# A 16-expert layer with its token blocks in the order of the experts, and each expert's weights loaded once

## The chip, the cores and the metric

The kernel runs on one core of a Trainium2 chip. TensorE (PE) multiplies matrices, VectorE (DVE) and ScalarE (ACT) do elementwise work, GpSimd (POOL) issues indirect transfers, SyncE (SP) issues plain ones; ACT issues some too. The metric is the device time of one execution in microseconds.

## The reference

A first block (two attention and feed-forward layers) is followed by a second block whose last part is a mixture of experts: 512 tokens of 1,024 features, 16 experts in 4 groups, two experts a token, hidden width 256.

```python
group_prob = softmax(ht @ w_group_router + group_bias); g_prob, g_idx = top_k(group_prob, 1)
in_group = expert logits of that group
e_val, e_loc = top_k(softmax(in_group), TOP_K)          # TOP_K = 2
weights = g_prob * e_val / sum(e_val)
a = einsum('td,edf->tef', ht, w_e_gate); u = einsum('td,edf->tef', ht, w_e_up)
out = (silu(a) * u * gates).reshape(t, -1) @ w_e_down.reshape(-1, d)
```

Only the two chosen experts of a token have a gate that isn't zero, so the kernel computes those alone.

## The kernel before

The mixture of experts runs in three parts, each a program block that all engines enter and leave together.

`route` computes each token's two experts and gives each of the 1,024 (token, expert) pairs a slot in a table of 23 blocks of 128 rows. Block e holds the first 128 tokens of expert e (e = 0 to 15); seven spill blocks hold what is over 128. DVE does this in a chain of small operations, and writes `spill_of`, the expert of each spill block.

`experts` first scatters the token rows into the table in device memory (eight indirect transfers on POOL), then works through the 23 blocks. A block needs its expert's weights: gate-up, 2 MiB in two halves (`moe_raw_gu`), and down, 1 MiB (`moe_raw_d`), each with two buffers that alternate by block. Every number is split into a high and a low part so that three fp32r products make one of fp32. The names: `moe_gu_hi`, `moe_d_hi`, `moe_xt_hi`, `moe_ht_hi` are the high parts, made by ACT's casts (of gate-up, down, the transposed tokens, the transposed hidden rows); `moe_gu_lo`, `moe_d_lo`, `moe_xt_lo`, `moe_ht_lo` the low parts, subtracted by DVE. ACT makes `moe_silu` and DVE `moe_hid` from the up product `moe_up_ps`; `moe_down_ps` holds the down product in two halves of 512 columns, of which ACT copies one and DVE the other into a row buffer (the copies named `moe_rows<-moe_down_ps`), which ACT then stores to `moe_out`.

The order within an engine is written out by hand, in a loop over blocks that prepares block b+1 while PE multiplies block b. In `x_hi`, `w_hi(b, h)`, `h_hi`, `down_hi`, `gate` (ACT), `x_lo`, `w_lo(b, h)`, `h_lo`, `down_lo`, `gated` (DVE), h is the half of the gate-up weights. PE takes, per block, `x_turn(b+1)`, `up(b, 0)`, `h_turn(b-1)`, `up(b, 1)`, `down(b-1)`. SP loads weights two blocks ahead; in its loop over b it waits for `gu_lo_done` of block b-2 before the gate-up halves and for `d_lo_done` of block b-2 before the down weights. ACT waits for the transfers themselves (`gu_in`, `d_in`). Weights of blocks 0 and 1 are loaded during the routing.

`combine` gathers each token's two result rows, weighs and adds them, and stores the output.

Of the kernel before, what the change touches and what calls it, by code (L numbers as in the profile page):

```python
# [20 lines left out]
F32 = mybir.dt.float32  # L21
# [47 lines left out]
SLOTS = BLOCKS * P  # L69

# [2155 lines left out]
class ExpertWeights:  # L2226


    def __init__(self, core, w, ctx):
        self.w = w  # L2230
        self.gu = [core.sb(f"moe_raw_gu{s}", [P, KD, 2 * HID], ctx=ctx) for s in range(2)]
        self.down = [core.sb(f"moe_raw_d{s}", [P, HB, D], ctx=ctx) for s in range(2)]
# [19 lines left out]
def route(core, w, hi, lo, share, slot, spill_of):  # L2252
# [4 lines left out]
    with ExitStack() as st:  # L2257
# [12 lines left out]
        spill_f = core.sb("route_spill_f", [1, SPILLS, EXPERTS], ctx=st)  # L2270
        spill_n = core.sb("route_spill_n", [1, SPILLS], ctx=st)
# [19 lines left out]
        with nc.Block() as block:  # L2291
# [40 lines left out]
            def _(dve):  # L2332
# [54 lines left out]
                more, upto, spill = (extra[:, n] for n in range(3))  # L2387
# [529 lines left out]
```

## Time and profile before

| | us |
|---|---|
| median of three runs (2405.3 to 2410.84) | 2410.56 |
| the profiled execution | 2403.36 |
| its span | 2401.6 |
| PE busy | 2096.2 (87%) |
| DVE busy | 1252.7 (52%) |
| ACT busy | 847.9 (35%) |

Shares over the span mix stages with different limits. The routing's last operations end at about 2102 us, the expert blocks run from there to about 2371 us, the rest is `combine`. The rows further down are of those stretches; all times in them count from the span's start.

### The profile page before, as it was taken

How to read it: one execution, taken by the hardware profiler on the slowest of the kernel's cores; microseconds unless marked ns; L12 is line 12 of the kernel's file. 1: busy time of each engine (PE TensorE's matmuls, PEld its weight loads, DVE VectorE, ACT ScalarE, POOL GpSimd, SP SyncE). 2: the span in 40 equal slices, each digit the busy share in tenths (PEclk: the TensorE clock that was granted, in tenths of full speed). 3: DMA queues.
4: the chain of work that ended last, by engine and by line, in shares of the span. 5: the costliest groups of instructions: out<-in, count | busy, mean ns of one | idle time of the engine just before them, and what ended most of it. 6: DMA issues, size and time to landing. Idle time of an engine off the chain costs nothing. (4 is left out here: it accounts for less than half of the span.)

```text
span 2401.6 us, 30205 instructions
## 1 busy us (share of the span) xinstructions
PE 2096.2 (87%) x11466; PEld 1769.4 (74%) x11466; DVE 1252.7 (52%) x2348; ACT 847.9 (35%) x1381; POOL 500.3 (21%) x342
## 2 busy tenths in 40 slices
PE   6988899799999699798979999988799999459994
PEld 6788677688888588776758888867787878347773
DVE  3676453544443547835454444438952232358895
ACT  3434332422221245333332221214334351147772
POOL 2653320000000136433100000004353334010001
PEclk9999888899999799888879999998899999679997
DMA  3111100512220121110033212106545531269995
GB/s 137 53 54 36 36 1 1 188 71 92 105 105 18 59 71 54 36 36 18 1 124 121 83 75 105 70 8 178 80 123 170 173 105 36 115 256 399 402 412 211
DMA packets 60623, 265.11 MB, mean 110 GB/s; under 512 B 15568, under 2 KB 20304, under 8 KB 36048
## 3 DMA queue, kind: packets, MB, share of 16 engines
q1 hardware_dynamic: 51568, 230.91, 27.7%
q10 hardware_dynamic: 6624, 24.12, 2.6%
q0 software_dynamic: 2304, 8.39, 0.9%
q8 instruction: 80, 1.31, 0.2%
q14 instruction: 47, 0.39, 0.1%
HBM read 240.36 MB, written 35.09 MB: 115 GB/s over the span
## 5 line engine op out<-in xcount | busy, mean ns | idle before, releaser
L415 PE MATMUL ffn_up<-f_hi,ffn_gu_hi 128*128 128x512 f32 x704 | 275.9, 392 | 15.2 <-DVE ffn_gu_lo L386 12.4
L415 PE MATMUL ffn_up<-f_lo,ffn_gu_hi 128*128 128x512 f32 x704 | 275.2, 391 | 0.0
L415 PE MATMUL ffn_up<-f_hi,ffn_gu_lo 128*128 128x512 f32 x704 | 275.0, 391 | 0.0
L1028 PE MATMUL fill_ps<-mix_whi,h_hi 128*128 128x256 f32 (+1 forms) x704 | 214.6, 305 | 15.3 <-DVE mix_wlo L914 8.3
L1028 PE MATMUL fill_ps<-mix_whi,h_lo 128*128 128x256 f32 (+1 forms) x704 | 205.2, 291 | 0.0
L1028 PE MATMUL fill_ps<-mix_wlo,h_hi 128*128 128x256 f32 (+1 forms) x704 | 205.0, 291 | 0.0
L369 DVE TENSOR_TENSOR ffn_silu<-ffn_silu,ffn_up 128x512 f32<-128x512 f32 x44 | 30.3, 688 | 292.9 <-ACT ffn_silu L341 292.9
L415 PEld LDWEIGHTS ffn_up<-f_hi,ffn_gu_hi 128*128 128x128 f32 x704 | 133.1, 189 | 44.0 <-DVE ffn_gu_lo L386 12.9
L1028 PEld LDWEIGHTS fill_ps<-mix_whi,h_hi 128*128 128x128 f32 x704 | 141.7, 201 | 29.3 <-issue 9.2
L381 DVE TENSOR_TENSOR x<-ffn_down,x 128x512 f32<-128x512 f32 x176 | 119.7, 690 | 80.5 <-PE ffn_down L430 79.7
L1485 POOL TENSOR_TENSOR w_lo<-two_raw,w_hi 128x1024 fp32r<-128x1024 f32 x48 | 123.9, 2596 | 168.6 <-ACT w_hi L1568 168.6
L1108 PEld LDWEIGHTS o_ps<-values,prob_t 128*128 128x128 f32 x800 | 119.0, 214 | 54.1 <-DVE prob_t L896 42.5
L1108 PE MATMUL o_ps<-values,prob_t 128*128 128x64 f32 x800 | 123.4, 291 | 38.3 <-DVE prob_t L896 34.8
L616 POOL TENSOR_TENSOR mix_wlo<-mix_raw,mix_whi 128x1024 fp32r<-128x1024 f32 x56 | 141.2, 2531 | 70.0 <-ACT mix_whi L675 60.2
L415 PEld LDWEIGHTS ffn_up<-f_hi,ffn_gu_lo 128*128 128x128 f32 x704 | 133.0, 189 | 28.0
L415 PEld LDWEIGHTS ffn_up<-f_lo,ffn_gu_hi 128*128 128x128 f32 x704 | 133.0, 189 | 27.6
L341 ACT ACTIVATE ffn_silu<-ffn_up 128x512 f32<-128x512 f32 x44 | 26.3, 598 | 343.6 <-PE ffn_up L415 343.6
L1028 PEld LDWEIGHTS fill_ps<-mix_whi,h_lo 128*128 128x128 f32 x704 | 142.0, 202 | 0.6
L1028 PEld LDWEIGHTS fill_ps<-mix_wlo,h_hi 128*128 128x128 f32 x704 | 141.6, 201 | 0.0
L887 DVE CUSTOM_DVE_ANT_0 s_ps<-s_ps,const 128x128 f32<-128x128 f32 (+1 forms) x124 | 58.9, 475 | 156.9 <-issue 156.9
L742 ACT ACTIVATE prob<-s_ps,neg_max 128x128 f32<-128x128 f32 (+3 forms) x160 | 84.5, 528 | 149.8 <-DVE neg_max L887 149.8
L430 PE MATMUL ffn_down<-ffn_d_hi,ffn_hid_hi 128*128 128x512 f32 x352 | 136.9, 389 | 0.0
(422 smaller groups left out, 5166.3 us busy)
## 6 DMA issues: line engine op xcount, KB each, us to landing
moe_raw_gu<-in_w_e_gu SPq DMA_DIRECT2D x46, 1024.0 KB, 11.9
mix_raw<-in_w_mix SPq DMA_DIRECT2D x30, 1024.0 KB, 4.9
two_raw<-in_w_two SPq DMA_DIRECT2D x25, 1024.0 KB, 5.1
moe_raw_d<-in_w_e_down SPq DMA_DIRECT2D x23, 1024.0 KB, 8.4
ffn_raw_gu<-in_w_gate SPq DMA_DIRECT2D x22, 1024.0 KB, 4.9
ffn_raw_gu<-in_w_up SPq DMA_DIRECT2D x22, 1024.0 KB, 6.2
ffn_raw_d<-in_w_down SPq DMA_DIRECT2D x22, 1024.0 KB, 4.8
moe_in<-in_zero SPq DMA_DIRECT2D x23, 512.0 KB, 7.7
```

Of the source, the lines that this page charges most:

```text
L341: nc.scalar.activation(act_t[:, b, :], up_ps[0][b][:], ACT.Silu).then_inc(silu_done, 1)
L369: nc.vector.tensor_tensor(act_t[:, b, :], act_t[:, b, :], up_ps[1][b][:], ALU.mult).then_inc(prod_done, 1)
L381: nc.vector.tensor_tensor(x_nt, down_ps[n % 4][:], x_nt, ALU.add).then_inc(added, 1)
L415: last = nc.tensor.matmul(up_ps[m][b][:], ww[:, m, k, b * P:(b + 1) * P], aw[:, k, :], start=n == 0, stop=n == 3 * KD - 1)
L430: last = nc.tensor.matmul(down_ps[n % 4][:], aw[:, k, t * P:(t + 1) * P], ww[:, k, c * 512:(c + 1) * 512], start=i == 0, stop=i == 3 * HB - 1)
L616: nc.gpsimd.tensor_tensor(w_lo[s][:, cols], w_raw[s][:, cols], w_hi[s][:, cols].bitcast(F32), ALU.subtract).then_inc(lo_done, 1)
L742: nc.scalar.activation(prob[i][:], s_ps[n % 3][:, 0:(i + 1) * P], ACT.Exp, bias=neg_max[:, i:i + 1], scale=-1.0, accum_out=row_sum[a % 2][ ...
L887: nc.vector.tensor_tensor_reduce(out=s, in0=s, in1=bias, scale=-(DIFF_D if DIF0 <= a < DSA0 else HEAD) ** -0.5, scalar=-NEG * 10, op0=ALU. ...
L1028: last = nc.tensor.matmul(b[:, 0:cols], aw[:, k, t * P:(t + 1) * P], ww[:, k, 0:cols], start=k == 0 and n == 0, stop=k == KD - 1 and n == 2)
L1108: last = nc.tensor.matmul(o_ps[:, i * HEAD:(i + 1) * HEAD], prob_t[n % 2][:, b * P:(b + 1) * P], val[:, b, v, :], start=b == 0, stop=b == i)
L1485: nc.gpsimd.tensor_tensor(w_lo[s][:, cols], w_raw[s][:, cols], w_hi[s][:, cols].bitcast(F32), ALU.subtract).then_inc(lo_done, 1)
```

## The change

Blocks now stand in the order of the experts: an expert with more than 128 tokens has its further blocks directly behind its first, and blocks that are left over at the end belong to expert 15. `route` writes `plan` in place of `spill_of`: for each block the number of experts begun (`PLAN_UPTO`) and the buffer that its weights lie in (`PLAN_PLACE`), for each expert how many blocks (`PLAN_DONE`) and how many weight halves (`PLAN_HALVES`) are through when its buffer is free. SP loads the weights of 16 experts instead of 23 blocks. It waits for each landing and passes it on by semaphores of its own (`gu_ready`, `d_ready`); ACT and DVE load their block's plan into registers and address the buffer by them. The order within ACT and DVE changes, and ACT alone copies the results.

```diff
 class ExpertWeights:
-        self.gu = [core.sb(f"moe_raw_gu{s}", [P, KD, 2 * HID], ctx=ctx) for s in range(2)]
+        self.gu = core.sb("moe_raw_gu", [P, 2, KD, 2 * HID], ctx=ctx)
...
 def route
-                tt(spill, upto, more, ALU.subtract)
-                link(nc.vector.scalar_tensor_tensor(spill, spill, 1.0 * P, const[:, C_SPILL:C_SPILL + EXPERTS], ALU.mult, ALU.add))
-                link(nc.vector.scalar_tensor_tensor(spilled, upto_here, P + 0.5, bcast(spill.unsqueeze(1), shape), ALU.is_gt, ALU.mult))
-                tt(own, upto_here, bcast(const[:, C_OWN:C_OWN + EXPERTS].unsqueeze(1), shape), ALU.add)
-                tt(own, own, spilled, ALU.add)
+                tt(first, upto, more, ALU.subtract)
+                link(nc.vector.scalar_tensor_tensor(base, first, 1.0 * P, const[:, C_OWN:C_OWN + EXPERTS], ALU.mult, ALU.add))
+                tt(own, before_ps[:].rearrange("p (t e) -> p t e", t=TB), bcast(base.unsqueeze(1), [P, TB, EXPERTS]), ALU.add)
...
-                shape = [1, SPILLS, EXPERTS]
-                tt(spill_f[:], bcast(upto[0:1].unsqueeze(1), shape), bcast(const[0:1, C_COUNT:C_COUNT + SPILLS].unsqueeze(2), shape), ALU.is_le)
-                link(nc.vector.tensor_reduce(spill_n[:], spill_f[:], AX, ALU.add))
-                link(nc.vector.tensor_scalar(spill_of[:], spill_n[:], EXPERTS - 1.0, None, ALU.min))
+                tt(first[0:1], first[0:1], expert, ALU.add)
+                tt(upto[0:1], upto[0:1], expert, ALU.add)
+                shape = [1, BLOCKS, EXPERTS]
+                tt(grid_f[:], bcast(first[0:1].unsqueeze(1), shape), bcast(const[0:1, C_COUNT:C_COUNT + BLOCKS].unsqueeze(2), shape), ALU.is_le)
+                link(nc.vector.tensor_reduce(plan_f[:, PLAN_UPTO:PLAN_UPTO + BLOCKS], grid_f[:], AX, ALU.add))
+                tt(grid_f[:], grid_f[:], bcast(const[0:1, C_SIGN:C_SIGN + EXPERTS].unsqueeze(1), shape), ALU.mult)
+                link(nc.vector.tensor_reduce(plan_f[:, PLAN_PLACE:PLAN_PLACE + BLOCKS], grid_f[:], AX, ALU.add))
+                link(nc.vector.tensor_scalar(plan_f[:, PLAN_PLACE:PLAN_PLACE + BLOCKS], plan_f[:, PLAN_PLACE:PLAN_PLACE + BLOCKS],
+                                             -1.0, 1.0, ALU.mult, ALU.add))
+                link(nc.vector.tensor_scalar(plan_f[:, PLAN_DONE:PLAN_DONE + EXPERTS], upto[0:1], 1.0, 1.0, ALU.mult, ALU.add))
+                link(nc.vector.tensor_scalar(plan_f[:, PLAN_HALVES:PLAN_HALVES + EXPERTS], upto[0:1], 2.0, 2.0, ALU.mult, ALU.add))
+                link(nc.vector.tensor_copy(plan[:], plan_f[:]))
...
 def experts
+        def of_block(engine, b):
+            n = PLAN_UPTO + b
+            return engine.value_load(plan[0:1, n:n + 1], min_val=1, max_val=EXPERTS), place_of(engine, b)
+        def raw_gu(place, h):
+            return w_moe.gu[:, bass.ds(place, 1), h * HK:(h + 1) * HK, :].rearrange("p s k n -> p (s k) n")
...
             def _(sp):
-                for b in range(2, BLOCKS):
-                    s = b % 2
-                    e = b if b < EXPERTS else spills[b - EXPERTS]
-                    for h in range(2):
-                        sp.wait_ge(gu_lo_done, 2 * (b - 2) + h + 1)
-                        w_moe.load_gu(sp, e, s, h)
-                    sp.wait_ge(d_lo_done, b - 1)
-                    w_moe.load_down(sp, e, s)
+                def gu_there(e):
+                    for h in range(2):
+                        sp.wait_ge(gu_in[e % 2][h], 16 * (e // 2 + 1))
+                    sp.sem_inc(gu_ready, 1)
...
+                for e in range(EXPERTS):
+                    if e >= 2:
+                        n = PLAN_HALVES + e - 2
+                        gu_used = sp.value_load(plan[0:1, n:n + 1], min_val=2, max_val=2 * BLOCKS)
+                        n = PLAN_DONE + e - 2
+                        d_used = sp.value_load(plan[0:1, n:n + 1], min_val=1, max_val=BLOCKS)
+                    if e >= 2:
+                        gu_there(e - 1)
+                        sp.wait_ge(gu_lo_done, gu_used)
+                        for h in range(2):
+                            w_moe.load_gu(sp, e, e % 2, h)
+                        down_there(e - 1)
+                        sp.wait_ge(d_lo_done, d_used)
+                        w_moe.load_down(sp, e, e % 2)
...
                 def w_hi(b, h):
-                    act.wait_ge(gu_in[s][h], 16 * (b // 2 + 1))
+                    if h == 0:
+                        upto[b], place[b] = of_block(act, b)
+                        act.wait_ge(gu_ready, upto[b])
...
-                def y_half(b):
+                def y_halves(b):
...
+                    for c in range(2):
+                        act.wait_ge(down_sum, 2 * b + c + 1)
+                        nc.scalar.copy(y[s][:, c * HD:(c + 1) * HD], down_ps[c][:]).then_inc(y_done, 1)
```

ACT's row of one pass of the loop, before, from one `moe_silu` to the next (`moe_rows<-moe_in` is the load of a later block's tokens, `moe_out<-moe_rows` the store of results):

```order
L2532 ACTIVATE moe_silu0<-moe_up_ps0 128x256
L2540 COPY moe_rows<-moe_down_ps0 128x512
L2486 DMA moe_rows<-moe_in 128x1024
L2502 CAST moe_xt_hi0<-moe_xt_ps0 128x512
L2502 CAST moe_xt_hi0<-moe_xt_ps1 128x512
L2510 CAST moe_gu_hi0<-moe_raw_gu0 128x2048
L2492 DMA moe_out<-moe_rows 128x1024
L2518 CAST moe_ht_hi0<-moe_ht_ps 128x256
L2510 CAST moe_gu_hi0<-moe_raw_gu0 128x2048
L2525 CAST moe_d_hi1<-moe_raw_d1 128x2048
```

The same pass of ACT in the changed kernel (`TENSOR_LOAD` and the `ISA` instructions behind it load a register from `plan`; a single `ISA` waits and sets the address of the instruction behind it):

```order
L2580 ACTIVATE moe_silu0<-moe_up_ps0 128x256
L2476 TENSOR_LOAD moe_plan
...
L2471 TENSOR_LOAD moe_plan
...
L2558 COPY moe_gu_hi0<-moe_raw_gu 128x2048
L2589 COPY moe_rows<-moe_down_ps0 128x512
L2589 COPY moe_rows<-moe_down_ps1 128x512
L2531 DMA moe_rows<-moe_in 128x1024
L2548 CAST moe_xt_hi0<-moe_xt_ps0 128x512
L2548 CAST moe_xt_hi0<-moe_xt_ps1 128x512
L2536 DMA moe_out<-moe_rows 128x1024
L2558 COPY moe_gu_hi0<-moe_raw_gu 128x2048
L2566 CAST moe_ht_hi0<-moe_ht_ps 128x256
L2573 COPY moe_d_hi1<-moe_raw_d 128x2048
```

The first half of the weights has moved ahead of the results and of x, a second result copy has come in, and `moe_ht_hi` stands behind the second half.

DVE's row of one pass before, from one `moe_d_lo` on:

```order
L2595 TENSOR_TENSOR moe_d_lo0<-moe_raw_d0,moe_d_hi0 128x2048
L2603 TENSOR_TENSOR moe_hid0<-moe_silu0,moe_up_ps0 128x256
L2611 COPY moe_rows<-moe_down_ps1 128x512
L2574 TENSOR_TENSOR moe_xt_lo0<-moe_xt_ps0,moe_xt_hi0 128x512
L2574 TENSOR_TENSOR moe_xt_lo0<-moe_xt_ps1,moe_xt_hi0 128x512
L2582 TENSOR_TENSOR moe_gu_lo0<-moe_raw_gu0,moe_gu_hi0 128x2048
L2589 TENSOR_TENSOR moe_ht_lo0<-moe_ht_ps,moe_ht_hi0 128x256
L2582 TENSOR_TENSOR moe_gu_lo0<-moe_raw_gu0,moe_gu_hi0 128x2048
L2595 TENSOR_TENSOR moe_d_lo1<-moe_raw_d1,moe_d_hi1 128x2048
```

The same pass of DVE in the changed kernel:

```order
L2649 TENSOR_TENSOR moe_d_lo0<-moe_raw_d,moe_d_hi0 128x2048
L2657 TENSOR_TENSOR moe_hid0<-moe_silu0,moe_up_ps0 128x256
L2471 TENSOR_LOAD moe_plan
...
L2636 TENSOR_TENSOR moe_gu_lo0<-moe_raw_gu,moe_gu_hi0 128x2048
L2626 TENSOR_TENSOR moe_xt_lo0<-moe_xt_ps0,moe_xt_hi0 128x512
L2626 TENSOR_TENSOR moe_xt_lo0<-moe_xt_ps1,moe_xt_hi0 128x512
...
L2636 TENSOR_TENSOR moe_gu_lo0<-moe_raw_gu,moe_gu_hi0 128x2048
L2643 TENSOR_TENSOR moe_ht_lo0<-moe_ht_ps,moe_ht_hi0 128x256
...
L2649 TENSOR_TENSOR moe_d_lo1<-moe_raw_d,moe_d_hi1 128x2048
```

The result copy is gone; x stands between the two weight halves, and `moe_ht_lo` directly ahead of `moe_d_lo`.

SP's row for one expert in the changed kernel, from one load of down weights to the next:

```order
L2246 DMA moe_raw_d<-in_w_e_down2 128x2048
L2508 TENSOR_LOAD moe_plan
L2508 ISA x2
L2510 TENSOR_LOAD moe_plan
L2510 ISA x2
L2242 DMA moe_raw_gu<-in_w_e_gu2 128x2048 x2
L2246 DMA moe_raw_d<-in_w_e_down2 128x2048
```

Before, the rows of `moe_raw_gu` (x2) and `moe_raw_d` alternated with nothing between them for the first 16 experts. The waits don't show in these rows: `gu_there` stands behind the second register load, ahead of the gate-up loads.

## Rows read from the trace of the kernel before

**Rows 1.** Busy time (instructions) of the engines in two stretches, clock, DMA share, GB/s.

```profile
core 0: us, PE busy (x) PEld busy (x) DVE busy (x) ACT busy (x) POOL busy (x), PEclk, DMA share, GB/s
2143.00:2289.00 146.00, 134.85 (x644) 107.19 (x643) 130.00 (x115) 108.19 (x113) 0.00 (x0) 1.00 1.00 396
2289.00:2351.00 62.00, 59.05 (x285) 47.04 (x284) 56.22 (x50) 47.28 (x49) 0.00 (x0) 1.00 1.01 405
```

**Rows 2.** Timeline of SP's queue: start, length, line, transfer, count.

```profile
2107.13 2.14 SPq L2239 DMA_DIRECT2D moe_raw_gu<-in_w_e_gu  x2
2143.32 0.33 SPq L2243 DMA_DIRECT2D moe_raw_d<-in_w_e_down  x1
2143.70 0.92 SPq L2239 DMA_DIRECT2D moe_raw_gu<-in_w_e_gu  x2
...
2204.26 0.33 SPq L2243 DMA_DIRECT2D moe_raw_d<-in_w_e_down  x1
...
2287.95 0.33 SPq L2243 DMA_DIRECT2D moe_raw_d<-in_w_e_down  x1
...
2348.32 0.33 SPq L2243 DMA_DIRECT2D moe_raw_d<-in_w_e_down  x1
```

**Rows 3.** Timeline of DVE through one block.

```profile
2201.95 2.29 DVE L2595 TENSOR_TENSOR moe_d_lo<-moe_raw_d,moe_d_hi 128x2048 fp32r<-128x2048 f32 x1
...
2204.48 0.69 DVE L2611 COPY moe_rows<-moe_down_ps 128x512 f32<-128x512 f32 x1
...
2205.08 1.28 DVE L2574 TENSOR_TENSOR moe_xt_lo<-moe_xt_ps,moe_xt_hi 128x512 fp32r<-128x512 f32 x2
...
2207.21 2.29 DVE L2582 TENSOR_TENSOR moe_gu_lo<-moe_raw_gu,moe_gu_hi 128x2048 fp32r<-128x2048 f32 x1 [0.85 <-ACT moe_gu_hi L2510]
...
2209.42 0.42 DVE L2589 TENSOR_TENSOR moe_ht_lo<-moe_ht_ps,moe_ht_hi 128x256 fp32r<-128x256 f32 x1
...
2209.99 2.29 DVE L2582 TENSOR_TENSOR moe_gu_lo<-moe_raw_gu,moe_gu_hi 128x2048 fp32r<-128x2048 f32 x1 [0.15 <-ACT moe_gu_hi L2510]
...
2212.20 2.28 DVE L2595 TENSOR_TENSOR moe_d_lo<-moe_raw_d,moe_d_hi 128x2048 fp32r<-128x2048 f32 x1
```

**Rows 4.** Timeline of ACT through the same block.

```profile
2203.84 1.07 ACT L2502 CAST moe_xt_hi<-moe_xt_ps 128x512 fp32r<-128x512 f32 x2 [1.57 <-PE moe_xt_ps L2640]
...
2205.27 1.90 ACT L2510 CAST moe_gu_hi<-moe_raw_gu 128x2048 fp32r<-128x2048 f32 x1 [0.35 <-DMA moe_raw_gu<-in_w_e_gu]
...
2208.05 1.91 ACT L2510 CAST moe_gu_hi<-moe_raw_gu 128x2048 fp32r<-128x2048 f32 x1 [0.60 <-DMA moe_raw_gu<-in_w_e_gu]
...
2209.86 1.91 ACT L2525 CAST moe_d_hi<-moe_raw_d 128x2048 fp32r<-128x2048 f32 x1
...
2211.94 0.57 ACT L2540 COPY moe_rows<-moe_down_ps 128x512 f32<-128x512 f32 x1
```

**Rows 5.** Timeline where the routing ends and the expert blocks begin.

```profile
2101.22 0.26 DVE L2336 TENSOR_TENSOR route_spill_f<-route_extra,const 1x112 f32<-1x112 f32 x1
...
2101.80 0.16 DVE L2408 TENSOR_SCALAR moe_spill_of<-route_spill_n 1x7 int32<-1x7 f32 x1
2102.49 3.70 ACT L2510 CAST moe_gu_hi<-moe_raw_gu 128x2048 fp32r<-128x2048 f32 x2 [14.38 <-PEq L2291]
...
2104.42 4.49 DVE L2582 TENSOR_TENSOR moe_gu_lo<-moe_raw_gu,moe_gu_hi 128x2048 fp32r<-128x2048 f32 x2 [2.45 <-ACT moe_gu_hi L2510]
```

**Rows 6.** Timeline of ACT and its DMA queue in the first blocks.

```profile
2133.69 1.07 ACT L2502 CAST moe_xt_hi<-moe_xt_ps 128x512 fp32r<-128x512 f32 x2 [3.33 <-PE moe_xt_ps L2640]
...
2140.56 0.33 ACTq L2486 DMA_DIRECT2D moe_rows<-moe_in  x1
2141.50 0.39 ACT L2532 ACTIVATE moe_silu<-moe_up_ps 128x256 f32<-128x256 f32 x1
```

**Rows 7.** DMA issues from 2100 to 2150: count, size, median time to landing.

```profile
moe_raw_d<-in_w_e_down SPq DMA_DIRECT2D x1, 1024.0 KB, 5.0
```

**Rows 8.** Busy time and clock, as rows 1, in the first layer.

```profile
164.00:168.00 4.00, 0.86 (x8) 0.66 (x6) 3.93 (x3) 0.00 (x0) 3.92 (x4) 1.00 0.15 27
```

More of the change, by code:

```diff
@@ L2230, in __init__ @@
         self.w = w
-        self.gu = [core.sb(f"moe_raw_gu{s}", [P, KD, 2 * HID], ctx=ctx) for s in range(2)]
-        self.down = [core.sb(f"moe_raw_d{s}", [P, HB, D], ctx=ctx) for s in range(2)]
+        self.gu = core.sb("moe_raw_gu", [P, 2, KD, 2 * HID], ctx=ctx)
+        self.down = core.sb("moe_raw_d", [P, 2, HB, D], ctx=ctx)
         self.gu_in = [[core.sem(f"moe_gu_in{s}{h}", ctx) for h in range(2)] for s in range(2)]
@@ L2249, in ahead, with route @@
             self.load_down(sp, s, s)
-def route(core, w, hi, lo, share, slot, spill_of):
+def route(core, w, hi, lo, share, slot, plan):
     nc = core.nc
@@ L2386, in _ @@
                 dve.wait_ge(counted, 1)
-                more, upto, spill = (extra[:, n] for n in range(3))
+                more, upto, first = (extra[:, n] for n in range(3))
                 link(nc.vector.tensor_scalar(more, count_ps[:], 1.0 * P, None, ALU.is_gt))
@@ L2403, in _, with experts @@
                 link(nc.vector.tensor_copy(slot[:], slot_f[:]))
-                shape = [1, SPILLS, EXPERTS]
-                tt(spill_f[:], bcast(upto[0:1].unsqueeze(1), shape), bcast(const[0:1, C_COUNT:C_COUNT + SPILLS].unsqueeze(2), shape), ALU.is_le)
-                link(nc.vector.tensor_reduce(spill_n[:], spill_f[:], AX, ALU.add))
-                link(nc.vector.tensor_scalar(spill_of[:], spill_n[:], EXPERTS - 1.0, None, ALU.min))
-def experts(core, w_moe, rows, slot, spill_of):
+                expert = const[0:1, C_EXPERT:C_EXPERT + EXPERTS]
+                tt(first[0:1], first[0:1], expert, ALU.add)
[10 more added lines that the diff above has]
+                link(nc.vector.tensor_copy(plan[:], plan_f[:]))
+def experts(core, w_moe, rows, slot, plan):
     nc = core.nc
@@ L2521, in down_hi @@
                     s = b % 2
-                    act.wait_ge(d_in[s], 16 * (b // 2 + 1))
+                    act.wait_ge(d_ready, upto[b])
                     if b >= 2:
                         act.wait_ge(down_sum, 2 * (b - 1))
-                    nc.scalar.copy(d_hi[s][:], w_moe.down[s][:]).then_inc(d_hi_done, 1)
+                    nc.scalar.copy(d_hi[s][:], raw_down(place[b])).then_inc(d_hi_done, 1)
                 def gate(b):
@@ L2569, in _ @@
             def _(dve):
+                place = {}
                 def x_lo(b):
@@ L2594, in down_lo @@
                     dve.wait_ge(d_hi_done, b + 1)
-                    nc.vector.tensor_tensor(d_lo[s][:], w_moe.down[s][:], d_hi[s][:].bitcast(F32),
+                    nc.vector.tensor_tensor(d_lo[s][:], raw_down(place[b]), d_hi[s][:].bitcast(F32),
                                             ALU.subtract).then_inc(d_lo_done, 1)
@@ L2769, in second_block @@
                                 rows=(rows, gain_row, w["ffn_gain2"].partition_broadcast(P)))
-                route(core, w, hi, lo, share, slot, spill_of)
-            experts(core, w_moe, rows, slot, spill_of)
+                route(core, w, hi, lo, share, slot, plan)
+            experts(core, w_moe, rows, slot, plan)
             combine(core, share, slot, out)
```

90 lines of the change are left out of this document (47 added, 43 removed).

## The prediction

> **What bounds the kernel now.** I read the busy time by stage first, then the timelines of SP, DVE and ACT through one block of the expert stage, since only that stage and the end of the routing change. In the first 146 us of the loaded part of the stage the DMA engines are busy for a share of 1.00 at 396 GB/s, in the next 62 us 1.01 at 405 GB/s, while PE is busy 59.05 of 62 us, DVE 56.22, ACT 47.28 [rows 1]. So transfers bound it, with PE and DVE close behind.
>
> The rhythm is best read on SP: each `down` load is issued as soon as DVE has finished the low part of the `down` weights two experts earlier. From the issue at 2143.32 to that at 2287.95 lie 14 blocks, 144.6 us or 10.33 us each; from there to 2348.32 six blocks, 60.4 us or 10.06 each [rows 2]. A block moves three transfers of 1 MiB and two of 0.5 MiB, 4.19 MB: 10.36 us at 405 GB/s, which agrees.
>
> Inside one block: DVE ends `moe_d_lo` at 2204.24, SP issues at 2204.26, ACT starts the next `moe_gu_hi` at 2205.27 after 0.35 us of waiting for its transfer, DVE starts `moe_gu_lo` at 2207.21 and begins the next `moe_d_lo` at 2212.20 [rows 2 to 4]. While ACT makes that first half, DVE copies its half of the result and splits x [rows 3]: it has other work in the wait.
>
> **What the change makes of the data.** Evaluating the reference's routing on the given inputs puts 50 to 80 of the 1,024 places on each expert. None exceeds 128, so block b belongs to expert b for b up to 15, and blocks 16 to 22 are empty and run with expert 15's weights. Seven sets of weights, 22 MB, are no longer fetched; all are in the last seven blocks. In the first sixteen every block still needs 4.19 MB. The saving can therefore show only in blocks 16 to 22, where the next bound is PE: 59.05/62 of 10.06 us, 9.6 us a block [rows 1, 2]. At most 0.5 us a block is to be had.
>
> **What it adds: a wait through SP.** ACT no longer waits for the transfer itself but for `gu_ready`, which SP raises. SP's program is one queue: at the end of its pass for expert e it waits until `moe_d_lo` of block e-2 is done and issues `down` of e; then the next pass loads two registers, and only then looks whether gate-up of e has landed and raises `gu_ready`. So ACT's `moe_gu_hi` of block e cannot start before DVE has finished `moe_d_lo` of block e-2, even when the weights have long been there. Behind ACT's wait stand the result copies, the x split and the second half of the weights; behind DVE's stand x, since `moe_gu_lo` is now ahead of it. DVE's only work left in the wait is `moe_hid`.
>
> One turn of this chain, from the end of one `moe_d_lo` to the next, in rows:
> - SP: 0.02 to the issue, 0.37 for the issue (2143.32 to 2143.70) [rows 2], then two register loads.
> - Registers: the trace shows none alone. When the stage begins, ACT starts at 2102.49, and SP has seven to load before its first issue at 2107.13. That issue only needed DVE's first half, done at 2104.42 + 2.29 = 2106.71, and elsewhere SP issues 0.02 us after DVE; so it was still loading until about 2107.1: 4.6 us for seven, 0.66 each [rows 2, 3, 5]. The lower bound is 0, if something else held SP. I take 0.66, as nothing else stands in its queue there: 1.32.
> - Semaphore to ACT with the new address instruction: 0.15, an estimate, from three steps of which the one visible from ACT to DVE takes 0.03 (2205.27 + 1.91 to 2207.21) [rows 3, 4].
> - ACT up to its second weight half: 1.81 for the first (the step 2208.05 to 2209.86), two result copies at 0.57 less the 0.10 by which neighbours overlap, 0.94, and the x pair, 1.07 less 0.10, 0.97: together 3.72. The second half itself takes 1.91, and 0.05 to DVE: 5.68 [rows 4]. DVE alone would be ready at 1.96 + 2.21 + 1.19 (1.28 less 0.09) = 5.36 [rows 3], so ACT's new order decides by 0.32.
> - DVE: second half 2.21 (the step 2209.99 to 2212.20), `moe_ht_lo` 0.42 less an overlap of 0.08, `moe_d_lo` 2.29: 4.84 [rows 3].
>
> The turn is 1.86 + 5.68 + 4.84 = 12.4 us, against 10.33. DMA then has slack: 10.36 of 12.4. PE needs 9.6 and waits the rest.
>
> Thirteen turns (e = 2 to 14) take 12.4; the turn for e = 15 has no register loads ahead of it, 11.1; the first two have no result copies and save 0.32 each. Sum 161.2 + 11.1 - 0.6 = 171.7 against 144.6: **+27.1 us**. With registers free every turn is 11.1 and the sum 154.8: +10.2.
>
> **The rest.** After that no wait on SP remains. Six periods at 9.9, between PE's 9.6 and the present 10.06: -1.0 (bounds -2.9 and 0). ACT's result copies cost 0.48 a block and DVE loses 0.60; ACT is busy 47.28 of 62 us [rows 1], so both are hidden; if ACT had no room, 0.48 times seven, 3 us.
>
> ACT loads two registers a block, DVE one. ACT's DMA issue at 2140.56 stands behind the activation that starts at 2141.50 and ran ahead of it [rows 6], so I take the loads to run ahead in the same way and cost nothing. Without that cover ACT would pay 1.32 in each of the last eight blocks, 10.6 us. DVE's falls in its wait for ACT.
>
> The end: `moe_ht_lo` ran 2.8 us ahead of `moe_d_lo`, one weight half between them [rows 3]; now it is directly ahead, so PE's last down products come one DVE step later: +2.2.
>
> The routing: the three operations behind the places, two on 112 elements and one on 7, become ten, four of them on 368 elements. From 0.16 at 7 to 0.26 at 112 elements, a slope of 0.95 ns an element, those four take 0.50 each [rows 5], with 0.04 between neighbours 2.2, and the six small ones 0.20 each: 3.4 against 0.8 now. Ahead of the places two operations on 64 elements go, 0.26 each by the same slope. That is +2.1 in front of the barrier that starts the scatter. Against it: ACT idles 3.33 us before the second x pair at the start [rows 6]; now one weight half of block 1 fills it, so the first `moe_d_lo` ends 2.2 earlier. Together -0.1. The wider constants, 32 columns more, go with the loads at the kernel's start, 2 ms ahead.
>
> **Sum:** 27.1 - 1.0 + 2.2 - 0.1 = +28.2 on the profiled execution's 2403.4, 2431.6. The three runs' median, 2410.56, is 7.2 above that execution; on it the forecast is 2438.8, **2439**.
>
> **Two pages weighed.** The Trainium skill, "Runtime: NRT & Kernel Launch", section "Instruction fetch mechanics", puts a register load at about 200 ns; that is for loads from HBM, as it tells them. An estimate by that page: 0.4 instead of 1.32, a turn of 11.5, and the sum 12 us lower; the row of SP's late first issue speaks for the larger price. The Trainium skill, "DMA: Bandwidth & Descriptors", section "Anatomy of one DMA", gives every transfer a fixed cost of about 2 us beside its bytes; the lone 1 MiB load here agrees, 5.0 us to landing [rows 7], 2.4 over its 2.6 at 405 GB/s.
>
> **The rivals.**
> 1. *Registers cheap* (17%). The turn is 11.1; but then the transfers bite. SP asks for gate-up of e only after gate-up of e-1 has landed. From the issue of `down` of e-1 the block's 10.36 us of transfers and those 2.4 give 12.8; the chain leaves 14.1 with dear registers, 11.5 with free ones. Since `down` goes out earlier against `gu_ready` as the turn grows, half the missing 1.3 is made up: turns lie between 11.1 and 11.7, the sum with the rest at +11 to +20: 2422 to 2430. For it: 0.66 is inferred from one place.
> 2. *ACT's register loads in the open* (10%). +10.6: 2449. Against it, the issue that ran ahead.
> 3. *PE's clock falls* in the new pause of some 2.9 us a block (4%). At a granted 0.50 in half of each block PE would need 14.4 us and set a turn near 15: 2475. Against it: a stretch with PE at work for 0.86 of 4 us kept a granted clock of 1.00, 2.4 GHz [rows 8].
> 4. *Not slower* (5%): SP is ahead of ACT after all. If `gu_ready` came by the time ACT reaches the half, the first 14 blocks would keep 10.33 and the last six go to 9.6: 2403.4 - 2.9 + 2.2 - 0.1 gives 2402.6, on the runs' median 2410. It is decided by whether `moe_d_lo` of block e-2 ends 1.9 us before ACT is through with block e-2; DVE's order, which has it next to last in a block, speaks against it.
>
> **The numbers.** The forecast itself has 64%, 2431 to 2448: 0.1 on the semaphores' 0.15 is 1.4 us over 14 turns, registers at 0.5 to 0.8 are 4, the last stage -1.9 to +4. The range 2418 to 2458 takes in rival 1, with the last stage at PE's bound, and rival 2 with transfers 0.5 us late in each turn, 7 us more. A change within 0.3%, 7 us, is what this kernel's measurement can't tell from none. Slower 0.93, same 0.04, faster 0.03, the last two from rival 4 and the low end of rival 1.
>
> **What would show it.** 32 gate-up and 16 `down` loads; in 14 blocks a DVE wait for `moe_gu_hi` of 3 to 4 us where there was about 1, PE waiting near 3 us for `moe_ht_lo`; DMA's share there near 0.83; SP's `down` issues 12.4 apart, then 11.1 once, and the last blocks at 9.9. I am wrong if `moe_gu_hi` starts less than 1 us after `moe_d_lo` ends, if the transfers still fill 1.00, or if the last blocks exceed 10.5.

## The result and the profile after

| | before | after |
|---|---|---|
| median, us (4 runs each) | 2408.88 (2405.3 to 2410.84) | 2436.14 (2428.83 to 2439.94) |
| ratio | 1 | 1.0127 [1.0108, 1.0146] |
| profiled execution, us | 2403.36 | 2436.5 |
| its span, us | 2401.6 | 2434.7 |

The change makes the kernel slower: by 1.3% as the ratio of the timed runs has it, by 27 us (1.1%) on the medians, by 33 us between the two profiled executions. Forecast were a median of 2439 and 28 us between the profiled executions. The data moved falls as the change says, from 265.11 to 243.13 MB.

The two windows of the expert stage, while weights arrive and afterwards (columns as in [rows 1], which they answer to):

```profile
2143.00:2318.00 175.00, 144.73 (x631) 114.50 (x630) 120.80 (x99) 112.41 (x125) 0.00 (x0) 0.91 0.89 321
2318.00:2381.00 63.00, 61.05 (x296) 48.95 (x295) 54.41 (x45) 51.91 (x58) 0.00 (x0) 1.00 0.28 92
```

The transfers, 1.00 busy at 396 GB/s before, are now at 0.89 and 321: they are no longer full, and no engine is full in their place. A stage in which nothing is busy is a stage that waits. SP's queue shows for what, with one turn (answers to [rows 2]):

```profile
2206.21 0.33 SPq L2246 DMA_DIRECT2D moe_raw_d<-in_w_e_down  x1
2207.77 0.80 SPq L2242 DMA_DIRECT2D moe_raw_gu<-in_w_e_gu  x2
2218.50 0.33 SPq L2246 DMA_DIRECT2D moe_raw_d<-in_w_e_down  x1
```

The two issues were 0.38 apart before (2143.32 to 2143.70), now 1.56: the register loads stand between them. The same turn on ACT and DVE (answers to [rows 3, 4]):

```profile
2207.84 1.91 ACT L2558 CAST moe_gu_hi<-moe_raw_gu 128x2048 fp32r x1 [4.26 <-SPq L2499]
...
2211.56 1.94 ACT L2558 CAST moe_gu_hi<-moe_raw_gu 128x2048 fp32r x1
```

```profile
2203.90 2.28 DVE L2649 TENSOR_TENSOR moe_d_lo<-moe_raw_d,moe_d_hi 128x2048 fp32r<-128x2048 f32 x1
...
2209.89 2.29 DVE L2636 TENSOR_TENSOR moe_gu_lo<-moe_raw_gu,moe_gu_hi 128x2048 fp32r<-128x2048 f32 x1 [3.38 <-ACT moe_gu_hi L2558]
...
2213.64 2.29 DVE L2636 TENSOR_TENSOR moe_gu_lo<-moe_raw_gu,moe_gu_hi 128x2048 fp32r<-128x2048 f32 x1 [0.26 <-ACT moe_gu_hi L2558]
...
2216.19 2.28 DVE L2649 TENSOR_TENSOR moe_d_lo<-moe_raw_d,moe_d_hi 128x2048 fp32r<-128x2048 f32 x1
```

`moe_d_lo` ends at 2206.18, SP issues at 2206.21, ACT starts 0.07 after SP's second issue, and the next `moe_d_lo` begins 12.29 after the last. The view of waits from 2143 to 2322 (engine, line, what it waited for, us in total, times, longest) says how often:

```profile
ACT moe_gu_hi L2558 <- SPq L2499: 61.5, 14, 5.5
DVE moe_gu_lo L2636 <- ACT moe_gu_hi L2558: 54.2, 27, 4.6
...
PE moe_down_ps L2717 <- DVE moe_ht_lo L2643: 30.3, 14, 4.8
```

Fourteen waits of ACT on line 2499, SP's wait for a landing and its signal, where there had been short ones on the transfers: the one queue between landing and ACT. PE's wait for `moe_ht_lo` comes to 2.2 on average.

### The profile page after: what moved, and what is told of

It is laid out like the page before. It is cut to its first block and busy times, and to the rows that moved or that the text cites. A ratio compares the mean times of both kernels' runs of the same rounds, so it can differ in the third digit from the quotient of the medians.

```text
span 2434.7 us, 30521 instructions
## 1 busy us (share of the span) xinstructions
PE 2106.4 (87%) x11466; PEld 1777.8 (73%) x11466; DVE 1239.2 (51%) x2330; ACT 859.4 (35%) x1404; POOL 502.4 (21%) x342
## 2 busy tenths in 40 slices
DMA packets 57602, 243.13 MB, mean 100 GB/s; under 512 B 15232, under 2 KB 19968, under 8 KB 35712
## 5 line engine op out<-in xcount | busy, mean ns | idle before, releaser
L418 PE MATMUL ffn_up<-f_hi,ffn_gu_hi 128*128 128x512 f32 x704 | 276.1, 392 | 15.0 <-DVE ffn_gu_lo L389 12.2
L418 PEld LDWEIGHTS ffn_up<-f_hi,ffn_gu_hi 128*128 128x128 f32 x704 | 133.1, 189 | 44.3 <-DVE ffn_gu_lo L389 13.0
L2636 DVE TENSOR_TENSOR moe_gu_lo<-moe_raw_gu,moe_gu_hi 128x2048 fp32r<-128x2048 f32 x46 | 105.4, 2292 | 68.8 <-ACT moe_gu_hi L2558 68.8
L745 ACT ACTIVATE prob<-s_ps,neg_max 128x128 f32<-128x128 f32 (+3 forms) x160 | 84.6, 529 | 149.7 <-DVE neg_max L890 149.7
```

The source lines that it names most:

```text
L418: last = nc.tensor.matmul(up_ps[m][b][:], ww[:, m, k, b * P:(b + 1) * P], aw[:, k, :], start=n == 0, stop=n == 3 * KD - 1)
L745: nc.scalar.activation(prob[i][:], s_ps[n % 3][:, 0:(i + 1) * P], ACT.Exp, bias=neg_max[:, i:i + 1], scale=-1.0, accum_out=row_sum[a % 2][ ...
L2636: nc.vector.tensor_tensor(gu_lo[s][:, h * HK:(h + 1) * HK, :], raw_gu(place[b], h), gu_hi[s][:, h * HK:(h + 1) * HK, :].bitcast(F32), ALU. ...
```

## The experiments

The profiled executions differ ahead of the expert stage by up to 15 us (DVE's first operation on `route_count_ps` stands at 2088.05 in e5, at 2102.88 in e7), in a part that no kernel here changes. So the stage is compared from that operation on, to the first `moe_d_lo` ("start"), over 14 blocks, over the last eight, and from there to the span's end. All us; the ratio is that of the timed runs. There is one profile for each kernel, and two kernels that should be alike in the first 14 blocks, after and e8, differ there by 3.5 us: a difference of that size in one column says little by itself.

| run | start | 14 blocks | last 8 | end | ratio to before |
|---|---|---|---|---|---|
| before | 42.9 | 144.5 | 76.6 | 39.5 | 1 |
| after | 44.1 | 175.2 | 77.9 | 40.0 | 1.0127 [1.0108, 1.0146] |
| e1_regs_early | 44.3 | 171.5 | 77.9 | 39.9 | 1.0124 [1.0105, 1.0143] |
| e2_regs_four | 44.0 | 185.3 | 78.0 | 39.9 | 1.0168 [1.0149, 1.0187] |
| e3_order_only | 40.9 | 149.7 | 85.0 | 40.0 | 1.0042 [1.0026, 1.0057] |
| e4_plan_old_order | 46.8 | 163.1 | 77.6 | 40.4 | 1.0100 [1.0083, 1.0117] |
| e5_pool_ready | 44.2 | 171.7 | 79.4 | 40.3 | 1.0116 [1.0085, 1.0146] |
| e6_pool_halves | 44.2 | 154.7 | 77.9 | 40.6 | 1.0039 [1.0022, 1.0057] |
| e7_best | 44.2 | 157.6 | 71.5 | 40.0 | 1.0024 [1.0002, 1.0045] |
| e8_act_regs_early | 44.0 | 178.7 | 77.7 | 40.1 | 1.0141 [1.0115, 1.0167] |
| e9_old_order_pool | 46.7 | 145.0 | 75.2 | 41.7 | 1.0036 [1.0017, 1.0055] |
| e10_mixed | 42.1 | 148.7 | 70.9 | 40.7 | 0.9983 [0.9966, 1.0000] |
| e11_sp_halves | 44.1 | 171.3 | 77.9 | 40.1 | 1.0101 [1.0074, 1.0128] |
| e12_ht_between | 43.9 | 175.4 | 73.9 | 40.0 | 1.0107 [1.0081, 1.0133] |

The theory: SP's chain (`moe_d_lo`, down issue, register loads, `gu_ready`) with the new order behind it sets the turn. Rivals: the order alone; the registers alone; the landing of the weights.

### Are the register loads in the chain, and at what price?

In e1 SP's two loads move into a function `used`, which is called for the next expert ahead of the wait for `moe_d_lo`; in e2 two loads are added, whose values are not used.

```diff
+                        later = used(e + 1) if e + 1 < EXPERTS else None
                         sp.wait_ge(d_lo_done, d_used)
                         w_moe.load_down(sp, e, e % 2)
```

> SP loads the two registers of the next expert ahead of its wait for moe_d_lo instead of behind its down issue. If the chain moe_d_lo, SP, gu_ready, ACT, DVE sets the turn: the time from a down issue to the next gate-up issue falls from 1.55 us to 0.4 or 0.5 where no landing is waited for, each of the 13 turns is 1.1 us shorter, 11.4 instead of 12.53, and the kernel takes about 2422 us (14 less than the changed kernel's 2436). The landing of gate-up may take part of that back: SP already waited 4.5 us for it in six passes, and with 1.1 us less a turn it would wait in more of them, turns of 11.4 to 11.9, 2422 to 2428. If the register loads lie beside other waits and another thing sets the turn (the order of ACT and DVE alone, or the transfers), the turn stays at 12.5 and the time at 2436.

```diff
                         d_used = sp.value_load(plan[0:1, n:n + 1], min_val=1, max_val=BLOCKS)
+                        for n in (PLAN_HALVES + e - 2, PLAN_DONE + e - 2):
+                            sp.value_load(plan[0:1, n:n + 1], min_val=1, max_val=2 * BLOCKS)
```

> SP loads four registers a pass in the chain instead of two; the values of the two new ones are not used. If register loads stand in the chain at 0.55 us each: 1.55 us from down issue to gate-up issue becomes 2.65, each of 13 turns 1.1 us longer less what the landing waits (4.5 us in all) give back, 13.3 to 13.6 a turn, and the kernel 2446 to 2450 us. If they cost about 0.2 us each, as loads that are cheap: 12.9 a turn, 2441. If they are not in the chain: 12.5 and 2436.

SP's queue in e2_regs_four:

```profile
2208.52 0.33 SPq L2246 DMA_DIRECT2D moe_raw_d<-in_w_e_down  x1
2211.19 0.80 SPq L2242 DMA_DIRECT2D moe_raw_gu<-in_w_e_gu  x2
2221.90 0.33 SPq L2246 DMA_DIRECT2D moe_raw_d<-in_w_e_down  x1
```

With four loads the two issues stand 2.67 apart. Of thirteen turns the first is 13.02, ten are 13.35 to 13.39 and two 13.7. With two loads it was 1.56 and, undisturbed, 12.27 to 12.29. So a load costs 0.55 us, all of it in the turn. With the loads moved away this price comes back in a single turn, but not in the time of the stage. SP's queue in e1_regs_early, two passes in a row:

```profile
2205.85 0.33 SPq L2246 DMA_DIRECT2D moe_raw_d<-in_w_e_down  x1
2206.31 0.87 SPq L2242 DMA_DIRECT2D moe_raw_gu<-in_w_e_gu  x2
2217.03 0.34 SPq L2246 DMA_DIRECT2D moe_raw_d<-in_w_e_down  x1
2219.82 0.80 SPq L2242 DMA_DIRECT2D moe_raw_gu<-in_w_e_gu  x2
2230.53 0.33 SPq L2246 DMA_DIRECT2D moe_raw_d<-in_w_e_down  x1
```

The first turn is 11.18, 1.1 less than an undisturbed one, as expected (the 11.4 of the expectation counts from the mean turn). In the next, SP sits 2.79 between its issues, for the gate-up asked for at 2206.31 hasn't landed, and the turn is 13.50. The 14 blocks fall by 3.7 instead of 14, and the ratio doesn't move: behind the wait that was shortened stood the landing, and the expectation's bad case (2428) was not bad enough.

### Which part, the plan or the order?

e3 puts the order of the change and its copies by ACT into the kernel before; e4 puts the old order and the split copies into the kernel after. ACT's loop in e3 against before, in e4 the reverse (DVE's likewise):

```diff
+                    if b + 1 < BLOCKS:
+                        w_hi(b + 1, 0)
                     if b >= 2:
-                        y_half(b - 2)
+                        y_halves(b - 2)
                     if b + 1 < BLOCKS:
                         x_hi(b + 1)
-                        w_hi(b + 1, 0)
```

> The kernel before with only the new order within ACT and DVE and the results taken by ACT alone; weights per block and routing as before. If the wait through SP is the cause and the order only lengthens the chain behind it: without that wait the transfers still bound, 10.33 a block for the first 14, the stage's start gains up to 2.2 us, the end loses 2.2, and the last blocks keep 10.0 to 10.1: 2405 to 2412 us, no difference that counts. If the new order itself costs (ACT's three steps between the weight halves, or the result copies): turns of 11 or more and 2420 or above.

> The changed kernel with the order of ACT and DVE of before and the results copied by both engines; blocks by expert, registers and SP's wait stay. If SP's wait holds ACT whatever the order, and the order sets what stands behind it: after gu_ready ACT now has only moe_ht_hi between the two weight halves, so DVE decides, 1.96 for the first half, 2.20, moe_ht_lo 0.34, 2.20 and moe_d_lo 2.29, 9.0 us; with SP's 1.5 and 0.15 for the semaphore a turn of 10.6 to 10.8 instead of 12.53, 13 turns 23 to 25 us less; start and end change by 2.2 each in opposite directions: about 2412 us. If the x split, which then stands ahead of the first weight half, is late (PE ended x only at the moment of gu_ready), up to 1.0 more a turn: 2425. If the wait on SP alone makes the loss, with nothing owed to the order: 2436.

The order alone costs 0.42%, the plan alone 1.00%, together 1.27%, which their intervals can't tell from the sum. Neither part alone makes the loss of the 14 blocks: 5.2 and 18.6 us against 30.7 for both. e4's undisturbed turns are 10.73, inside the 10.6 to 10.8 worked out, but the mean is 11.65, again by SP's waits for landings (turns up to 13.96). e3 fell outside what was expected, and it had no SP wait. Its two windows, to be read against [rows 1]:

```profile
2143.00:2289.00 146.00, 132.43 (x619) 105.35 (x617) 117.82 (x95) 110.37 (x123) 0.00 (x0) 0.98 1.00 386
2289.00:2351.00 62.00, 55.44 (x259) 44.16 (x259) 47.42 (x40) 43.75 (x51) 0.00 (x0) 0.97 0.99 375
```

The DMA engines look as full as before (0.99), yet move 375 GB/s instead of 405. With two buffers the load for a block can only be asked for when the block two before it is through, so two turns are about one landing and one pass over the block. The pass, from the start of ACT's first weight half to the end of `moe_d_lo`, is 10.5 in most blocks of e3 and 9.0 to 9.4 in most of the kernel before. In the first 14 blocks ACT starts on the weights 1.0 sooner after their issue (10.1 in the mean, 11.1 before), which makes up for part of it; in the last eight that time is 10.5 in both kernels, and the longer pass stays: these blocks pay 8.4, of which 2.2 stand in the very last turn (8.34 against 6.15), although the transfers are "busy". That the pass is the cause is read from these times; no run lengthens it and nothing else.

### The queue that signals, and what it waits for

Now GpSimd, idle after its scatter, passes the landings on instead of SP (e5), then half by half as ACT had waited before (e6); e11 has the halves with SP still signalling.

```diff
             def _(pool):
...
+                for e in range(2, EXPERTS):
+                    for h in range(2):
+                        pool.wait_ge(gu_in[e % 2][h], 16 * (e // 2 + 1))
+                    pool.sem_inc(gu_ready, 1)
...
             def _(sp):
...
-                        gu_there(e - 1)
                         sp.wait_ge(gu_lo_done, gu_used)
```

> GpSimd, idle after its scatter, waits for the landings of experts 2 to 15 and raises gu_ready (both halves) and d_ready; SP only loads registers, waits for free buffers and issues. If the loss comes from SP being one queue for landings and issues: gu_ready comes at the landing itself. From a moe_d_lo end to the moe_d_lo end two blocks later lie 1.55 us to the gate-up issue, 9.5 to 10.5 for both halves to land and 10.7 for ACT and DVE, 21.7 to 22.7, so 10.9 to 11.4 a turn; the 14 turns up to the last expert 152 to 159 us instead of 175, and the kernel 2413 to 2420. No wait of SP for a landing is left. If ACT's and DVE's chain alone held the turn, or GpSimd is slow to signal (1 us or more), turns of 11.5 to 12.3 and 2423 to 2436.

The edit of e6, against e5:

```diff
-                    pool.sem_inc(gu_ready, 1)
+                        pool.sem_inc(gu_ready[h], 1)
...
-                        act.wait_ge(gu_ready, upto[b])
+                    act.wait_ge(gu_ready[h], upto[b])
```

> As the run with GpSimd raising the readiness, and one semaphore for each half of the gate-up weights, as ACT waited before the change. The first half lands about 2.6 us (1 MiB at 405 GB/s) before the second, and ACT has 3.7 us of work between them: two turns are 2.6 us shorter than with both halves, 1.3 each, 9.6 to 10.1 by the chain, so that the transfers bind again at 10.4 to 10.7 (the new order alone cost 0.4 a block there): 145 to 150 us for the 14 turns, and the kernel 2406 to 2413. If waiting for both halves costs nothing, as much as the run with one semaphore: 2413 to 2420.

For e11 SP's loop gets the same two semaphores:

```diff
                         sp.wait_ge(gu_in[e % 2][h], 16 * (e // 2 + 1))
-                    sp.sem_inc(gu_ready, 1)
+                        sp.sem_inc(gu_ready[h], 1)
```

> The changed kernel with one semaphore for each half of the gate-up weights, raised by SP behind its down issue and register loads as before. If SP's queue (moe_d_lo, issue, two register loads) sets the turn, the first half's landing was no part of it where SP did not wait: the 14 turns lose at most the 4.5 us of landing waits, 171 to 175 us instead of 175, and the kernel takes 2431 to 2436. If the demand for both halves is by itself the cause, as the 17 us between the two runs with GpSimd suggest: 155 to 160 us and 2417 to 2421. The first would mean that neither edit alone pays, since each leaves the other wait in place.

Over the 14 blocks:

| | both halves | each half |
|---|---|---|
| SP signals | 175.2 | 171.3 |
| GpSimd signals | 171.7 | 154.7 |

Either edit alone gives 3.5 to 4 us, the two together 20.5. ACT's start needs two things: SP's chain, and the landing of all 2 MiB. Where one of the two no longer holds ACT back, the other does so until almost the same time: a mean turn is 12.2 to 12.3 with either alone. e5 therefore missed its expectation, and e11 met the first of its two. One round of e5, from SP, ACT and SP again:

```profile
2170.08 1.61 SPq L2242 DMA_DIRECT2D moe_raw_gu<-in_w_e_gu  x2
...
2195.60 0.80 SPq L2242 DMA_DIRECT2D moe_raw_gu<-in_w_e_gu  x2
```

```profile
2183.47 1.90 ACT L2560 CAST moe_gu_hi<-moe_raw_gu 128x2048 fp32r x1 [4.04 <-POOLq L2495]
```

From issue to ACT it is 13.4 us here and 12.3 in the mean, not the 9.5 to 10.5 that I took from the median landing in the kernel after (9.5). That median mixes first and second halves, and ACT waits here for the second. The remaining 12.1 are ACT, DVE and SP as expected.

e11 is also the cleanest test of the turn: thirteen turns, eleven of them between 11.9 and 12.3 and two of 12.6 and 12.9, then 11.15 once, where SP has no registers to load.

### The last blocks

> The changed kernel; ACT loads its two registers for block b+2 behind its down weights of block b, ahead of its wait for silu, instead of behind silu. If the register loads behind silu make ACT's 0.86 us of idle before moe_gu_hi in six blocks: that idle goes (5.2 us in the window of the last blocks falls near 0), and where they set the period of 10.0 the six blocks run at 9.3 to 9.6, 2 to 4 us less: about 2432. If the period of 10.0 has another cause (moe_ht_lo behind the second weight half), the idle goes and the period stays: 2436. The first 14 turns are unchanged in both, 175 us, since there ACT waits for SP anyway.

```diff
-                        upto[b], place[b] = of_block(act, b)
+                        if b < 2:
+                            upto[b], place[b] = of_block(act, b)
...
                     down_hi(b)
+                    if b + 2 < BLOCKS:
+                        upto[b + 2], place[b + 2] = of_block(act, b + 2)
                     gate(b)
```

> The changed kernel with moe_ht_hi and moe_ht_lo back between the two weight halves; everything else, SP's wait, ACT's register loads behind silu and the results by ACT, as changed. The first turns by the chain: 0.28 more on ACT and 0.34 less on DVE, so 12.2 instead of 12.3, and about 171 to 175 us for the 14. The last stage: if the place of moe_ht_lo made the period of 10.0, the six periods fall to 9.3 to 9.5 with the register loads still behind silu, and the last moe_d_lo comes 6.2 instead of 8.45 behind the one before it: 71.5 to 73 us instead of 77.9 from block 14 to 22, and the kernel 5 to 6 us below the changed one's 2436, of which 2.2 stand at the end. If both are needed (place and early register loads), the periods stay at 9.8 to 10.0 and only the end gains 2.2: 2434.

```diff
+                    if b >= 1:
+                        h_hi(b - 1)
                     if b + 1 < BLOCKS:
                         w_hi(b + 1, 1)
-                    if b >= 1:
-                        h_hi(b - 1)
```

(and `h_lo` ahead of `w_lo(b + 1, 1)` in the same way on DVE). In the kernel after ACT idles 0.86 us ahead of `moe_gu_hi` in six of the last blocks, which looked like its register loads:

```profile
2327.84 1.92 ACT L2558 CAST moe_gu_hi<-moe_raw_gu 128x2048 fp32r x1 [0.86 <-issue]
```

In e8 the loads are early and the idle is gone, and DVE's period is what it was:

```profile
2343.25 2.28 DVE L2652 TENSOR_TENSOR moe_d_lo<-moe_raw_d,moe_d_hi 128x2048 fp32r<-128x2048 f32 x1
...
2353.25 2.28 DVE L2652 TENSOR_TENSOR moe_d_lo<-moe_raw_d,moe_d_hi 128x2048 fp32r<-128x2048 f32 x1
```

In e12 the loads stay late and the period falls:

```profile
2351.91 2.28 DVE L2649 TENSOR_TENSOR moe_d_lo<-moe_raw_d,moe_d_hi 128x2048 fp32r<-128x2048 f32 x1
...
2361.23 2.28 DVE L2649 TENSOR_TENSOR moe_d_lo<-moe_raw_d,moe_d_hi 128x2048 fp32r<-128x2048 f32 x1
```

The six periods are 9.32 to 9.34, where the kernel after has 10.0 four times and then 9.63 and 9.76; at the end it is 6.20 instead of 8.45. So in this order the idle was no cause: it sat where another wait would have been. The place of `moe_ht` behind the second weight half made the 10.0. In e12 `moe_gu_hi` starts right behind silu (2351.27, then 2351.54) with the loads still between them in the program. The 0.27 is less than one load took on SP, so the loads had run ahead of silu, which waits for nothing there.

The order of before, which also has `moe_ht` between the halves, doesn't reach 9.32: e9 below keeps 10.0. There ACT waits up to 2.0 us a block for PE's `moe_xt_ps` (from 2300 to 2350):

```profile
ACT moe_xt_hi L2552 <- PE moe_xt_ps L2699: 11.4, 6, 2.0
```

In that order the loads behind silu seem to cost something: five periods of e4, which has them there, are 10.3, and e9, which has them early, keeps 10.0.

### Put together

e7 is e6 with e8 and e12. e9 has the readiness by halves and e8's loads with the old order. e10 adds to e9: SP's loads early (e1), the tables made by DVE beside ACT's first weights, and in the first two passes and from block 16 on the order of e7. The edit that e10 alone has:

```diff
+                        if b == 1:
+                            act.wait_ge(planned, 1)
...
+                    if w_first(b):
+                        w_hi(b + 1, 0)
                     if b >= 2:
-                        y_half(b - 2)
+                        y_half(b - 2, both=w_first(b))
...
+                make_plan(dve)
                 for h in range(2):
                     w_lo(0, h)
```

> GpSimd raises the readiness half by half, moe_ht_hi and moe_ht_lo stand between the two weight halves as before, and ACT loads its two registers for block b+2 behind its down weights of block b, ahead of the wait for silu. The first 14 turns as with readiness by halves, 144 to 150 us. Blocks 16 to 22: if the register loads after silu and the late moe_ht_lo made the 10.0 of the changed kernel, PE's own 9.6 or a little less remains, 2 to 4 us less over the stage, and the end wins back 2.2: 2400 to 2408 us, at best 0.2 per cent under the kernel before. If 10.0 has another cause, the last blocks stay at 10.0 and the kernel takes 2406 to 2412.

> The old order of ACT and DVE with the results copied by both engines, blocks by expert, GpSimd raising the readiness half by half, ACT's registers loaded ahead of the wait for silu: the change without SP's wait and without the new order. If these two are the whole loss, the first 14 blocks are those of the kernel before (144.5 us, transfers), blocks 16 to 22 run at 9.6 to 10.0 without transfers (0.4 to 3 us less over the stage), the end is that of the kernel before and the routing costs 2.1: 2404 to 2410 us against its 2406 to 2409. If something else of the plan costs (copies from an address that a register gives, 0.05 to 0.15 us each, three a block on ACT and DVE), 2412 to 2420.

> Put together from the runs: GpSimd raises the readiness half by half, SP and ACT load registers ahead of their waits, the tables are made by DVE at the start of the expert stage beside ACT's first weights and not ahead of the scatter; the order of before while weights arrive (blocks 2 to 15), and the weights first with results taken by ACT in the first two passes and from block 16 on. Expected from the parts: the scatter 3 us earlier than in the changed kernel and as early as before, the first 14 turns at 145 us, the last eight at 71.5 to 73 (before 76.6), the end as before: 2 to 6 us under the kernel before, 2397 to 2405 against 2403. If the start loses what the end wins: 2403 to 2408.

e9's 14 blocks take 145.0 against 144.5: the signalling (by SP, for both halves at once) and the order are the whole loss of these blocks, and addressing by registers costs nothing there that shows. Its ratio is still 1.0036: the start is 3.8 longer (tables, and ACT's first loads) and the end, for a reason not found, 2.2. e7 shows the last blocks at 9.32 but keeps 157.6 in the first, 12.6 more than e9, from which it differs in the order and in the result copies by ACT alone. e10's two windows, while weights arrive and afterwards:

```profile
2146.00:2282.00 136.00, 123.72 (x593) 98.69 (x592) 117.15 (x103) 99.58 (x103) 0.00 (x0) 1.00 0.98 386
2282.00:2336.00 54.00, 54.00 (x265) 44.61 (x264) 50.11 (x42) 46.96 (x53) 0.00 (x0) 1.00 0.32 108
```

In the last blocks PE's records leave no gap in 54 us, so an earlier operand would gain nothing there. The whole is 0.9983 [0.9966, 1.0000], about 4 us under the kernel before; the interval ends at no difference, and in the profile the four parts of the table together are only 1.1 us shorter. By the two ratios it is 1.4% under the kernel after. What the last blocks win (5.7 in the profile) the first ones give back in part (4.2); why they take 148.7 and not e9's 145.0 is open.

## Why the prediction was right, and which steps missed

**The time: right, in part by luck.** 2439 against 2436.14. The loss lies in the 14 blocks while weights arrive (175.2 - 144.5 = 30.7 of the span's 33.1), with the traffic that was named (22 MB less, DMA share 0.89; 0.83 was forecast). The median came within 3 us because the profiled execution before was 5.5 under its median and the one after was not; between the profiled executions, on which the sum was made, the forecast was 4.9 short.

**The cause: the chain that was named, and one more.** SP's chain sets the undisturbed turn, as e2 and e11 show. But the forecast called the transfers "in slack", and e5, which takes ACT's start out of this chain, wins 3.5 of the 30.7 us. The change also made ACT wait for both halves of gate-up at once, and that alone holds the turn at nearly the same length. The forecast weighed the landing only in rival 1, and the wait for both halves nowhere.

**The turn: 12.4 forecast, 12.27 where SP waits for no landing.** The turn without register loads, 11.1 forecast, was 12.27 in the change itself, where SP waited 1.2 for a landing, and 11.15 in e11. The register loads were mis-sized: 0.66 each forecast, 0.55 measured by e1 and e2. The forecast had read them from SP's late first issue at 2107.13 [rows 2]; counted from ACT's start at 2102.49, seven loads at 0.55 end 0.8 before it, and 0.4 before the DVE half that it needed. So something else held SP there for the last 0.4, and it was not found. The Trainium skill, "Runtime: NRT & Kernel Launch", section "Instruction fetch mechanics", has about 200 ns a load for loads from HBM; an estimate by that is 0.4 a turn for four loads in place of two. The trace doesn't agree for these, which read a table on the chip: 1.1.

**The 14 blocks: +27.1 forecast, +30.7 measured.** The step that missed is the one that left SP's waits for landings at nothing in the forecast itself, with the transfers "in slack". By the view of its waits SP waited for gate-up in six passes, 4.5 us together, the last of them the 1.2 ahead of the turn for e = 15. Kernels with the same SP chain gave 171.3 (e11), 175.2, 175.4 (e12) and 178.7 (e8); what sets how many passes are late was not found.

**Rival 1 (registers cheap) was priced wrong.** It had turns of 11.1 to 11.7 because half of what the landing lacks would be made up. e1 is that case: a mean of 12.25 and a ratio hardly different from the change's own. Nearly nothing was made up. Its 2.4 us beside the bytes come from [rows 7], a load that SP issued with two more 0.38 us behind it; the section of the Trainium skill that was weighed with it ("DMA: Bandwidth & Descriptors", "Anatomy of one DMA") gives its 2 us for transfers issued by GpSimd.

**"Transfers bound it": only half.** By e3 the stage before was also a round of two buffers, in which some 1.5 us more of work behind the landing cost 5 us in 14 blocks and 8 in the last eight at a DMA share of 0.99 to 1.00. So the new order, with the copies by ACT, was not hidden, though the forecast had it so.

**The last blocks: 9.9 forecast, five periods of 10.0 and two of 9.6 and 9.8 measured, for another reason.** I set them between PE's 9.6 and the present 10.06; that the mean came out at 9.9 is luck. With PE's records without a gap the period is 9.32 (e12, e7, e10), and the place of `moe_ht` costs the 0.68 above it, which no step named. That ACT's register loads cost nothing held in this order: e8 took their idle away and won nothing, so rival 2 falls.

**The end: +2.2 forecast;** the last `moe_d_lo` comes 8.45 after the one before it, 6.15 before: +2.3, and e12 takes it back.

**Routing and start: -0.1 forecast, +1.2 measured** (42.9 to 44.1). The tables cost the 2.1 forecast: from `route_count_ps` to the end of the last table 5.99 against 3.84. The order's early weight half won 2.0 in e3 and 2.4 here, 2.2 forecast. What failed is "ACT's loads cost nothing" at this one place: ACT's first `moe_gu_hi` starts 1.96 after the end of DVE's last table operation, 0.53 before, +1.43. The change puts two register loads there with nothing to cover them; no run takes them away alone.

**Rival 3, the clock: seen, without its price.** In the changed kernel the granted clock falls after some pauses of PE to the level of 1.2 GHz for a while, which the row of 4 us at 1.00 [rows 8] had spoken against (clock, DMA share and GB/s at the end of each row, PE's busy time first):

```profile
2150.00:2154.00 4.00, 0.31 (x1) 0.31 (x2) 4.00 (x5) 2.59 (x4) 0.00 (x0) 0.66 1.02 421
2152.00:2156.00 4.00, 2.31 (x6) 1.83 (x7) 4.00 (x4) 0.59 (x2) 0.00 (x0) 0.50 0.77 322
...
2216.00:2220.00 4.00, 3.67 (x10) 2.91 (x11) 2.80 (x3) 0.00 (x0) 0.00 (x0) 0.57 0.91 333
```

It sets no turn here: in e11 and e2 nearly all turns have one length, that of SP's chain, at a mean clock of 0.92 and 0.87 (2143 to 2318), so PE's slack in a turn takes it up.

## What to carry to other kernels

When a queue gets both to watch landings and to issue the next loads, each wait in it becomes a wait of all that stand behind its signals; give the signalling to an idle engine, and at the grain at which the consumer worked before. A saving of traffic is worth only what the next bound leaves: here 22 MB less won at most 6 us, in the last blocks and only with another order (e10), and the signalling and order that came with it cost 31. With two buffers, a full DMA share isn't the test of a bandwidth bound: lengthen the consumer and see whether the turn follows.

## What the runs showed of the hardware that was not expected

- A register load from a table on the chip takes 0.55 us on SP, in series (1.56, 2.67 and 0.46 us between two issues with two, four and no loads).
- A full DMA share doesn't mean full rate: 0.99 at 375 GB/s in e3, 1.01 at 405 in the kernel before.
- An idle gap that the profile shows directly ahead of an operation can be removed (0.86 us in six blocks, e8) without any effect on the period of 10.0.
